# The QKV front of the next sliding-window block moved into the attention of the current one

### What is the reference?

```python
def swa_qkv(h, w_in, q_gain, k_gain, pos):
    proj = h @ w_in                              # 2048 x 1024 @ 1024 x 1536
    q = proj[..., :nq].reshape(B, T, 16, 64)
    k = proj[..., nq:nq + nk].reshape(B, T, 4, 64)
    v = proj[..., nq + nk:].reshape(B, T, 4, 64)
    q = rope(rms_norm(q, q_gain), pos, inv)      # norm and rotary over each head of 64
    k = rope(rms_norm(k, k_gain), pos, inv)
    return q, k, v

def sink_attention(q, k, v, mask, sinks):        # blocks of 128 queries on 256 keys
    s = jnp.einsum('bnqhgd,bnkhd->bnhgqk', q, k).astype(F32) * (64 ** -0.5)
    s = jnp.where(mask[None, :, None, None], s, -jnp.inf)
    p = jax.nn.softmax(jnp.concatenate([s, sink], axis=-1), axis=-1)[..., :-1]
    return jnp.einsum('bnhgqk,bnkhd->bnqhgd', p.astype(v.dtype), v)
...
    return o @ w_out, k[:, T - L:], v[:, T - L:]
```

### What was edited?

The body of the block is cut into functions: the projection (`front_proj`), four pieces of the rest of the front (`front_parts`, p0 to p3), the transposes of q and k (`front_tr`), `scores`, `pvnorm`, and the output (`outp`). Block 0 runs its front alone. Then iteration n issues the projection and p0 of block n+1, scores of head 0, and for each head the scores of the next head, the V product of this one and one more piece of the front of block n+1; after the heads come the transposes of block n+1 and the output of block n. The square of the head norm goes from VectorE to ScalarE. The transposed q gets a second buffer.

```diff
-        qT = A("qT", [8, 128], BF16)
+        qTs = [A(f"qT{i}", [8, 128], BF16) for i in range(2)]
...
+        def front_proj(n, tok0, htk):
             bi, bk = self.bank(3)
             for j in range(3):
                 for dc in range(8):
                     self.mm(self.psf(bi + j)[0:n, :], HT[:, dc, tok0:tok0 + n], wsi[j][:, dc, :], dc == 0, dc == 7, [ksi[j]] + htk, [bk[j]])
+            return bi, bk
+
+        def front_parts(n, tbl, bi, bk, vdst_ops):
...
-            self.tt(sq[0:n], qk[0:n], qk[0:n], ALU.mult, ["qk"], ["sq"])
...
+            def p0():
+                self.act(qkf[0:n, :], ps[0:n, 0:1280], AF.Copy, bk, ["qk"])
+                vdst_ops(ps, bk)
+                self.act(sqf[0:n, :], qkf[0:n, :], AF.Square, ["qk"], ["sq"])
+                self.reduce(sst[0:n, 0, :], sq[0:n], ALU.add, ["sq"], [("sst", 0)])
+                self.act(sst[0:n, 1, :], sst[0:n, 0, :], AF.Sqrt, [("sst", 0), "epsb"], [("sst", 1)], scale=1.0 / HD, bias=self.epsb[0:n, 0:1])
+                self.recip(sst[0:n, 2, :], sst[0:n, 1, :], [("sst", 1)], [("sst", 2)])
+
+            def p1():
+                self.tt(qk[0:n], qk[0:n], sst[0:n, 2, :].unsqueeze(2).broadcast_to([n, 20, 64]), ALU.mult, ["qk", ("sst", 2)], ["qk"])
+                self.tt(qk[0:n], qk[0:n], gqk[0:n], ALU.mult, ["qk", "gqk"], ["qk"])
+
+            def p2():
+                self.tt(ta[0:n], x1, cs, ALU.mult, ["qk", "scos"], ["sta"])
+                self.tt(tb[0:n], x2, sn, ALU.mult, ["qk", "ssin"], ["stb"])
+                self.tt(qkr[0:n, :, 0:32], ta[0:n], tb[0:n], ALU.subtract, ["sta", "stb"], ["qkr"])
+
+            def p3():
+                self.tt(ta[0:n], x2, cs, ALU.mult, ["qk", "scos"], ["sta"])
+                self.tt(tb[0:n], x1, sn, ALU.mult, ["qk", "ssin"], ["stb"])
+                self.tt(qkr[0:n, :, 32:64], ta[0:n], tb[0:n], ALU.add, ["sta", "stb"], ["qkr"])
+                self.act(q_r[0:n], qkr[0:n, 0:16, :], AF.Copy, ["qkr"], ["q_r"])
+                self.act(kdup[0:n], qkr[0:n, 16:20, :].unsqueeze(2).broadcast_to([n, 4, 2, 64]), AF.Copy, ["qkr"], ["kdup"])
+            return [p0, p1, p2, p3]
...
+        if nblk > 0:
+            bi, bk = front_proj(128, 0, [("HT", 0)])
+            for p in front_parts(128, 0, bi, bk, mk_vdst(0)):
+                p()
+            front_tr(0)
+        for n_ in range(nblk):
+            nxt = n_ + 1 < nblk
+            parts = None
+            if nxt:
+                bi, bk = front_proj(128, (n_ + 1) * 128, [("HT", n_ + 1)])
+                parts = front_parts(128, n_ + 1, bi, bk, mk_vdst(n_ + 1))
+                parts[0]()
+            scores(n_, 0)
+            for hk_ in range(4):
+                if hk_ + 1 < 4:
+                    scores(n_, hk_ + 1)
+                pvnorm(n_, hk_)
+                if nxt and hk_ < 3:
+                    parts[hk_ + 1]()
+            if nxt:
+                front_tr(n_ + 1)
+            outp(n_)
```

More of the change, by code:

```diff
@@ L855, in swa @@
         wso, kso = self.W["so"], self.wkey["so"]
-        def qkv_front(n, tok0, htk, tbl, vdst_ops):
+        def front_proj(n, tok0, htk):
             bi, bk = self.bank(3)
@@ L861, in qkv_front @@
                     self.mm(self.psf(bi + j)[0:n, :], HT[:, dc, tok0:tok0 + n], wsi[j][:, dc, :], dc == 0, dc == 7, [ksi[j]] + htk, [bk[j]])
+            return bi, bk
+        def front_parts(n, tbl, bi, bk, vdst_ops):
             ps = self.psf(bi, 3)
             qkf = qk.rearrange("p a b -> p (a b)")
-            self.act(qkf[0:n, :], ps[0:n, 0:1280], AF.Copy, bk, ["qk"])
-            vdst_ops(ps, bk)
-            self.tt(sq[0:n], qk[0:n], qk[0:n], ALU.mult, ["qk"], ["sq"])
-            self.reduce(sst[0:n, 0, :], sq[0:n], ALU.add, ["sq"], [("sst", 0)])
@@ L868, in qkv_front @@
[L868 to L871, removed]
+            sqf = sq.rearrange("p a b -> p (a b)")
             x1 = qk[0:n, :, 0:32]; x2 = qk[0:n, :, 32:64]
@@ L885, in swa, with qkv_front, mk_vdst, vdst @@
+        def qkv_front(n, tok0, htk, tbl, vdst_ops):
+            bi, bk = front_proj(n, tok0, htk)
+            for p in front_parts(n, tbl, bi, bk, vdst_ops):
+                p()
+        nblk = self.swa_blocks
+        def mk_vdst(n_):
             vb = vaug[n_ % 3]; vbk = f"vaug{n_ % 3}"
-            ktb = kTd[n_ % 3]; ktk = f"kTd{n_ % 3}"
-            def vdst(ps, bk, vb=vb, vbk=vbk, n_=n_):
+            def vdst(ps, bk):
                 self.act(vb[:, :, 0:64], ps[:, 1280:1536].rearrange("p (a b) -> p a b", a=4), AF.Copy, bk, [vbk])
@@ L892, in vdst, with front_tr @@
                     P.dma("sp", self.dout["vp"][:, :], vf, slot="vpo", reads=["vf"])
-            qkv_front(128, tok0, [("HT", n_)], n_, vdst)
+            return vdst
+        def front_tr(n_):
+            qT = qTs[n_ % 2]; qTk = f"qT{n_ % 2}"
+            ktb = kTd[n_ % 3]; ktk = f"kTd{n_ % 3}"
             if n_ == NT - 1:
@@ L899, in swa @@
                 self.tr(pb[:, cc, :], q_r[:, 2 * cc:2 * cc + 2, :].rearrange("p a b -> p (a b)"), ident, ["q_r", "ident"], tk)
-            self.act(qT, pb, AF.Copy, tk, ["qT"])
+            self.act(qT, pb, AF.Copy, tk, [qTk])
             ti, tk = self.bank()
@@ L905, in swa, with scores @@
             self.act(ktb, pb[:, 0:4, :], AF.Copy, tk, [ktk])
+        def scores(n_, hk_):
+            qT = qTs[n_ % 2]; qTk = f"qT{n_ % 2}"
             kbs = ([n_ - 1] if n_ > 0 else []) + [n_]
             nkb = len(kbs)
[L908 to L911, removed]
-                for kbi, kb_ in enumerate(kbs):
[L913 to L932, removed]
@@ new lines, in scores @@
+            pt = pT[hk_ % 2]; ptk = f"pT{hk_ % 2}"
+            si, sk_ = self.bank(2)
+            w_ = nkb * 256
+            for kbi, kb_ in enumerate(kbs):
+                for hf in range(2):
+                    self.mm(self.psf(si + hf)[:, kbi * 256:(kbi + 1) * 256],
+                            kTd[kb_ % 3][hf * 64:(hf + 1) * 64, hk_, :], qT[hf * 64:(hf + 1) * 64, 2 * hk_:2 * hk_ + 2, :],
+                            True, True, [f"kTd{kb_ % 3}", qTk], [sk_[hf]])
+            m0 = 0 if n_ > 0 else 1
@@ new lines, in scores, with pvnorm @@
+            for hf in range(2):
+                self.act(pt[:, hf, 0:w_], self.psf(si + hf)[:, 0:w_], AF.Exp, [sk_[hf]], [ptk], scale=HD ** -0.5)
+                pv4 = pt[:, hf, 0:w_].rearrange("p (k g q) -> p k g q", g=2, q=128)
+                self.tt(pv4, pv4, band[:, m0:m0 + nkb, :].unsqueeze(2).broadcast_to([128, nkb, 2, 128]), ALU.mult, [ptk, "band"], [ptk])
+        def pvnorm(n_, hk_):
+            kbs = ([n_ - 1] if n_ > 0 else []) + [n_]
+            nkb = len(kbs)
+            pt = pT[hk_ % 2]; ptk = f"pT{hk_ % 2}"
+            pvi, pvk = self.bank()
+            pv = self.psf(pvi)[:, 0:260].rearrange("p (a b) -> p a b", a=4)
+            for j in range(4):
+                hf, g_ = j % 2, j // 2
+                for kbi, kb_ in enumerate(kbs):
+                    self.mm(pv[:, j, :], pt[:, hf, kbi * 256 + g_ * 128:kbi * 256 + g_ * 128 + 128], vaug[kb_ % 3][:, hk_, :],
+                            kbi == 0, kbi == nkb - 1, [ptk, f"vaug{kb_ % 3}"], pvk)
+            self.tt(dn[:, 0, :], pv[:, :, 64], esink[:, 4 * hk_:4 * hk_ + 4], ALU.add, pvk + ["esink"], [("dn", 0)])
+            self.recip(dn[:, 1, :], dn[:, 0, :], [("dn", 0)], [("dn", 1)])
+            self.tt(o_n[:, 4 * hk_:4 * hk_ + 4, :], pv[:, :, 0:64], dn[:, 1, :].unsqueeze(2).broadcast_to([128, 4, 64]), ALU.mult,
+                    pvk + [("dn", 1)], ["o_n"])
@@ L933, in swa, with outp @@
+        def outp(n_):
             ti, tk = self.bank()
@@ L944, in swa @@
             next_norm(n_)
+        if nblk > 0:
+            bi, bk = front_proj(128, 0, [("HT", 0)])
+            for p in front_parts(128, 0, bi, bk, mk_vdst(0)):
+                p()
+            front_tr(0)
[16 more added lines that the diff above has]
+            outp(n_)
         if "nosample" in self.dbg:
             self.free("scos", "ssin", "gqk", "esink", "esinkp", "ones", "qk", "sq", "qkr", "sta", "stb", "sst", "q_r", "kdup",
-                      "vf", "vaug0", "vaug1", "vaug2", "qT", "kTd0", "kTd1", "kTd2", "pT0", "pT1", "o_n", "oT", "dn")
+                      "vf", "vaug0", "vaug1", "vaug2", "qT0", "qT1", "kTd0", "kTd1", "kTd2", "pT0", "pT1", "o_n", "oT", "dn")
             return
@@ L953, in swa @@
         P.dma("sp", vs_out[:, 0:124, :], cv[:, 4:128, :], slot="vso")
-        self.free("vf", "vaug0", "vaug1", "vaug2", "qT", "kTd0", "kTd1", "kTd2", "pT0", "pT1", "o_n", "oT", "dn")
+        self.free("vf", "vaug0", "vaug1", "vaug2", "qT0", "qT1", "kTd0", "kTd1", "kTd2", "pT0", "pT1", "o_n", "oT", "dn")
         vfs = A("vfs", [256], F32); vdn = A("vdn", [4, 2, 64], BF16)
```

### Where does the old version spend its time?

One profiled execution on the slowest core, in us unless ns is written; L12 is line 12 of the kernel. 1 busy time (PEld: TensorE's weight loads), 2 busy tenths in 40 slices (PEclk: granted clock), 3 DMA queues, 4 the chain that ended last, 5 costly groups with the idle time before them and its releaser, 6 DMA issues.

```text
span 3406.2 us, 32115 instructions; the slowest of 8 cores (3393.2 to 3406.2 us)
## 1 busy us (share of the span) xinstructions
PE 2147.9 (63%) x10887; PEld 972.1 (29%) x11062; DVE 1334.5 (39%) x2099; ACT 853.1 (25%) x1459; POOL 54.3 (2%) x70
## 2 busy tenths in 40 slices
PE   0666778777766669999861234242434342999998
PEld 0222333333322234444330112121111121444444
DVE  0444545555444433333450243434343432333344
ACT  0333343344333321111130122222222224111111
POOL 1000000000000000000000000000000000000000
PEclk9878889999777789999985556565656565999999
DMA  9111522422411222212102000000000023122212
GB/s 192 50 50 58 112 74 85 110 87 87 101 50 50 62 50 38 38 29 41 26 1 51 0 0 0 0 0 0 0 0 0 0 58 82 25 38 38 38 19 102
DMA packets 112047, 157.02 MB, mean 46 GB/s; under 512 B 14928, under 2 KB 64592, under 8 KB 111824
## 3 DMA queue, kind: packets, MB, share of 16 engines
q0 software_dynamic: 54496, 57.82, 10.9%
q1 hardware_dynamic: 57392, 97.15, 8.6%
HBM read 168.06 MB, written 48.76 MB: 64 GB/s over the span
## 4 chain that ended last, share of the span: by engine, by line
PE 57%; DVE 15%; ACT 11%; issue 10%; DMA 5%; SPq 1%; DVEq 1%; ACTq 0%
PE PS L388 54%; DVE R L397 11%; ACT R L394 11%; PE PS L391 3%; DMA R<-swa_q_norm 2%; DVE R L401 1%; DMA R<-norm_mix 1%; DMA R<-swa_sinks 1%; DVE R L411 1%; SPq L118 1%; ACT L394 1%; DVE R L417 1%; DMA R<-norm_ffn 1%; DVEq L213 1%; DVE R L405 0%
## 5 line engine op out<-in xcount | busy, mean ns | idle before, releaser
L388 PE MATMUL PS<-R 128*128 128x512 bf16 (+8 forms) x9539 | 2020.4, 371 | 498.6 <-DVE R L397 359.0
L388 PEld LDWEIGHTS PS<-R 128*128 128x128 bf16 (+2 forms) x9714 | 857.6, 105 | 1615.6 <-issue 896.8
L394 ACT ACTIVATE R<-PS 128x512 bf16<-128x512 f32 (+8 forms) x762 | 434.3, 577 | 1525.6 <-PE PS L388 1205.6
L397 DVE TENSOR_TENSOR R<-R,PS 128x1024 f32<-128x1024 f32 (+4 forms) x512 | 482.6, 946 | 789.8 <-PE PS L388 760.3
L391 PE MATMUL PS<-R 128*128 128x128 bf16 (+1 forms) x1348 | 161.2, 281 | 754.8 <-DVE R L401 365.3
L397 DVE TENSOR_TENSOR R<-R 128x512 bf16<-128x512 bf16 (+9 forms) x449 | 290.3, 654 | 456.8 <-ACT R L394 437.3
L394 ACT ACTIVATE R<-R 128x1024 bf16<-128x1024 f32 (+7 forms) x413 | 291.3, 717 | 639.2 <-DVE R L397 354.8
L391 PEld LDWEIGHTS PS<-R 128*128 128x128 bf16 (+1 forms) x1348 | 122.0, 127 | 813.1 <-issue 803.5
L405 DVE SCALAR_TENSOR_TENSOR R<-R,PS 128x1024 f32<-128x1024 f32 x128 | 152.6, 1221 | 191.6 <-PE PS L388 191.2
L397 DVE TENSOR_TENSOR R<-PS,R 128x256 bf16<-128x256 f32 (+6 forms) x272 | 141.1, 519 | 188.6 <-PE PS L391 82.8
L411 DVE RECIPROCAL R<-R 128x1 f32<-128x1 f32 (+3 forms) x218 | 44.5, 204 | 381.8 <-ACT R L394 374.8
(11 more groups left out here) (14 smaller groups left out, 21.0 us busy)
## 6 DMA issues: line engine op xcount, KB each, us to landing
R<-state SPq DMA_DIRECT2D x64, 512.0 KB, 3.5
ss_out<-R SPq DMA_DIRECT2D x64, 512.0 KB, 2.8
R<-w_ffn_in POOLq DMA_DIRECT2D x16, 1024.0 KB, 11.4
R<-xp SPq DMA_DIRECT2D x16, 512.0 KB, 22.0
R<-w_ret_in POOLq DMA_DIRECT2D x8, 1024.0 KB, 11.9
R<-w_ffn_out POOLq DMA_DIRECT2D x8, 1024.0 KB, 14.6
yp<-R SPq DMA_DIRECT2D x16, 512.0 KB, 2.7
R<-w_ffn_in POOLq DMA_DIRECT2D x8, 768.0 KB, 9.8
```

The source lines that it names most:

```text
L388: return self.P.op("pe", lambda e: e.matmul(out, lhsT=lhsT, rhs=rhs, start=start, stop=stop), reads, writes)
L394: return self.P.op("act", lambda e: e.activation(out=out, in_=in_, func=func, **kw), reads, writes)
L397: return self.P.op(eng, lambda e: e.tensor_tensor(out=out, in0=in0, in1=in1, op=op), reads, writes)
```

### How fast was the old version?

| | before |
|---|---|
| time, median of two runs | 3410.54 us |
| the profiled execution: its own time | 3407.85 us |
| its span on the slowest core (core 4) | 3406.2 us |
| PE / DVE / ACT busy, share of the span | 63% / 39% / 25% |
| TensorE clock granted, mean of the span, core 4 | 0.804 |
| 1950 to 2750 us, all of it SWA prompt: PE / DVE / ACT busy per 100 us | 31 to 40 / 31 to 39 / 24 to 28 us |
| the same stretch, granted clock | 0.58 to 0.64 |

### What did the forecast say?

The prediction took latency along one chain of blocks as the bound: a block from 57.6 to about 50.3 us, fifteen overlapping, 110 us less, plus a little in the last block, gave 3303 us; range 3272 to 3338 us.

### Faster or slower?

Change in run time: -4.2%.

The kernel went from 3412.9 to 3271.09 us (medians of 10 and 11 runs), a ratio of 0.9581 with a 95% interval of 0.9571 to 0.9592: 4.2% faster, where 3.2% was forecast.

What follows compares the result with a forecast made beforehand.

Steps and rivals of the forecast that it cites:

- bound by latency: SWA prompt: TensorE, VectorE and ScalarE each busy under 41%, blocks following as one chain, 57.6 us between projection copies.
- VectorE's order sets the pace: Attention after the first Exp: VectorE's order of heads, normalizations and pieces takes 19 us to the last piece's end.
- the pieces are paid: Norm and rotary pieces of the next front, between the heads: charged on VectorE at their full 8.28 us.
- Two table loads a block: ScalarE in each block: table loads stay two, since the Sqrt of p0 follows that of the tile norm.
- the last block gains a little: Last block of the SWA prompt: gains a little by the look-ahead of scores; no size given.
- The stretch that shortens: Block from projection copy to output projection: 30.5 us for 37.8, so a block goes from 57.6 to about 50.3 us.
- copy to first Exp: Start of the stretch: copy, square, reduce and Sqrt take 5 us, the Exp table load 1.3 us.
- first Exp to the end of the last piece: Heads: two of 2.4 us, then per further head normalization 0.9 us, a piece and half a head; 19 us.
- copies and transposes 5: End of the stretch: copies and transposes of q, k and the output add 5 us.
- The part that was to stay: Out-projection, tile norm and the following QKV projection: remain in series, about 20 us.
- The way to miss it: Projection matmuls fall to 0.43 us each, some 5 us more a block; ends at 3380 us, within 2% (chance 0.11).

### Why was the prediction right in kind and short in size?

**What the gain is.** The change made the kernel 142 us faster (ratio 0.9581), and it holds two separate gains of like size. The look-ahead takes waits out of the attention of a block; the overlap takes the copies and transposes of q and k off the chain. With the score look-ahead alone, and no overlap of blocks, the kernel took 3332.16 us (ratio 0.976): the four heads of a block, from the first Exp to the end of the last normalization, shrink from 15.6 to 11.2 us, because a head's scores no longer stand in TensorE's order behind the product with V of the head before (the first Exp of a further head waited 1.9 to 2.0 us for them before, at most 0.2 us with the look-ahead), and ScalarE makes the Exp of the next head while VectorE masks this one. With the overlap alone, and no look-ahead, it took 3331.03 us (ratio 0.9756). There the norm and rotary work is not hidden: it lengthens the heads by 9.1 us for its 8.28 us. What leaves the chain is the rest of the front behind it: copies, transposes and evictions of q and k, which with a table load of 1.3 us, that stays, took 5.8 us from the last rotary operation to the first Exp; they now run beside the last head and the output's transposes.

Each alone brings some 82 us, and both 142, not 164. That is not because one takes the other's waits: from the projection copy (ScalarE takes the projection out of PSUM) to the end of the copy of the output's transposes a block is 5.0 us shorter with the look-ahead, 4.4 us with the overlap and 9.0 us with both (means of 14 blocks and 8 cores). The rest of the block, with the 40 large matmuls, differs: 0.4 and 0.9 us shorter with one part alone, where the granted clock of the stage was 0.63 and 0.64, and 0.2 us longer with both, at 0.61 as before. What made the clock differ was not tested.

**That the stage is bound by latency: right.** The prediction read from engines under 41% busy that blocks follow as one chain, and counted along it. The gain came with the granted clock at 0.61 before and after, and with the same matmuls. Before the change TensorE was busy for 215 of 600 us of this stage, with a DMA share of 0.00. The Trainium skill, Perfetto Trace Analysis, section Roofline, says that low matmul and HBM utilization together mean a kernel bound by stalls or dependencies; the trace agrees.

**That VectorE's order sets the pace and the pieces are paid: right.** The prediction charged the three pieces of norm and rotary work at full length. With all three issued behind the last head the kernel's ratio was 0.9646, and its prompt only 14.7 us longer than the changed one's, 1 us a block; 124 us would have been lost had they been hidden. In the heads VectorE is idle for about 5 us with or without the pieces between them: they do not fill its waits, which come back behind each piece.

**Two table loads a block: right.** The Sqrt of the next front follows that of the tile norm, so there is still one load for Sqrt and one for Exp. The profile's page after the change counts as many loads in the whole kernel as the one before, 80:

```profile
L394 ACT ACT_TABLE_LOAD x80 | 102.6, 1283 | 307.9 <-PE PS L388 181.0
```

The Trainium skill, ScalarE: Activation LUTs, section What ACT_TABLE_LOAD costs, gives about 1283 ns for the load and about 1380 ns for a drain at every switch. The load agrees; the drain does not show here, since Sqrt starts at 2214.22 us for 0.31 us, the load begins at 2214.55, and Exp follows at 2215.84. The measurement decides: this switch cost 1.3 us.

**That the last block gains a little: wrong.** The sum took 15 overlapped blocks at 7.3 us each, 110 us, and some 2 us back for the two ends without working them out (3410.5 less 110 is 3300.5, the forecast 3303). The last block carries no front and keeps the look-ahead: it ends 27.4 us after the one before it, for 57.1 us. It gives back 29.7 us, while the first block loses 15.4. Together that is 5 us more than one more interval of 8.85 us.

**The stretch that shortens, 30.5 us for 37.8: mis-sized, this is the step that failed.** From the projection copy to the output projection the forecast took 7.3 us off, and so had 50.3 us for the interval. In one block after the change, read in the timeline, this stretch is 28.55 us, and as a mean it is 28.5 us for 37.5: 9.0 us less. By terms: copy to first Exp 6.3 forecast, 5.97 measured; first Exp to the end of the last piece 19 forecast, 17.6 measured (2215.84 to 2233.44 us); copies and transposes 5, measured 5.0. (The three forecast terms make 30.3, not 30.5.) The largest miss is the heads: the first two were charged 2.4 us each, Exp and mask in strict turn, but the look-ahead overlaps the Exp of the second head with the masks of the first, and both took 4.06 us (2215.84 to 2219.90). The same effect makes the look-ahead worth 4.7 us a block in the heads where it stands alone, as a mean, and the forecast gave it no term of its own.

The part that was to stay, output projection to the next copy, became 0.2 us longer as a mean, so an interval saves 8.85 us and not 7.3. Over 15 that is 23 us; with the 5 us of the ends, the forecast of 110 us becomes the 138 us that the prompt gave. The measured time lies 1 us under the lower end of the range.

The old lengths were read from single blocks: 57.6 us from one, 37.8 us from the next, counted to the second of its 16 matmuls, since the record of the first is missing. Before the change intervals lie between 55.3 and 57.9 us, with a mean of 56.6; the 7.3 us hang only on the 37.8, whose mean is 37.5.

**The way to miss it: hardly came.** It had the large matmuls of both projections fall to 0.43 us each, some 5 us more a block. The output projection ran 16 in 6.06 us at a granted clock of 0.59, and the next projection 24 in about 6.6 us at 0.80. As means, the output projection with its wait took 6.3 us for 5.9 before, at a granted clock of 0.60 for 0.64, and the QKV projection 6.9 us for 7.1, at 0.79 for 0.78: together 0.2 us a block.

### What carries over to other kernels?

A change that "overlaps" two stages is better read as a new chain per iteration, walked through in the program's order: work that moves between waiting operations of the engine that sets the pace need not be hidden, and cost 7.5 of its 8.3 us here, since the waits came back behind each piece; what left the chain were the legs of latency on other engines (copies, transposes, evictions). Look-ahead inside the iteration and overlap across iterations are separate gains; price each by itself, with the interval split into its parts, and count the first and the last iteration one by one. Read the old interval as a mean over the loop, not from one pass.

### What was not expected?

The kernel with the pieces behind the heads, with the same work in each block, shows intervals that are not constant: on core 0 from 47.7 to 50.25 us, where the changed kernel's first 14 stay between 47.4 and 48.0. In two of its blocks the matmuls behind the norm's transposes took unequal time for equal work (core 2, then core 0):

```profile
2267.33 6.84 PE L388 MATMUL PS<-R 128*128 128x512 bf16 x32
```

```profile
2355.55 8.43 PE L388 MATMUL PS<-R 128*128 128x512 bf16 x32
```

Both rows hold the projection's 24 and the 8 matmuls of the first scores. The granted clock over the first row is 0.86, over the second 0.70: the same matmuls ran at the higher clock for more of the one than of the other. The two rows differ by 1.6 us, intervals of this kernel by up to 2.5 us, with no change in the order of the work; what makes the clock differ from block to block was not tested.
